# The 32 sample tokens' gated-linear-attention outputs, made in four groups of 32 array columns

**Trace summary.** One profiled execution on the slowest core, in us unless ns is written; L12 is line 12 of the kernel. 1 busy time (PEld: TensorE's weight loads), 2 busy tenths in 40 slices (PEclk: granted clock), 3 DMA queues, 4 the chain that ended last, 5 costly groups with the idle time before them and its releaser, 6 DMA issues.

```text
span 1284.4 us, 23701 instructions; the slowest of 8 cores (1279.7 to 1284.4 us)
## 1 busy us (share of the span) xinstructions
PE 1220.4 (95%) x8606; PEld 658.2 (51%) x8606; DVE 562.7 (44%) x947; ACT 558.7 (43%) x1143; POOL 93.6 (7%) x126
## 2 busy tenths in 40 slices
PE   2899999999999999999999999999999999999994
PEld 1565674554464455445544444456655555554442
DVE  3564442135424622561356455532245454555236
ACT  6565434145416631661453334421137364766222
POOL 0000010001000100010001111100000000000001
PEclk9999999999999999999999999999999999999997
DMA  8978684552855574485539999738644456546978
GB/s 250 192 155 148 130 110 97 66 64 85 132 67 66 142 123 62 85 169 78 64 102 190 188 183 187 140 52 132 82 56 76 58 67 93 66 75 128 152 141 276
DMA packets 110776, 151.90 MB, mean 118 GB/s; under 512 B 5448, under 2 KB 84872, under 8 KB 108440
## 3 DMA queue, kind: packets, MB, share of 16 engines
q0 software_dynamic: 84016, 88.65, 47.6%
q1 hardware_dynamic: 26360, 61.60, 17.7%
q10 hardware_dynamic: 288, 0.14, 0.0%
HBM read 193.58 MB, written 29.10 MB: 173 GB/s over the span
## 4 chain that ended last, share of the span: by engine, by line
PE 88%; DMA 4%; ACT 3%; issue 2%; DVE 1%; DVEq 0%; SPq 0%; POOL 0%; ACTq 0%; POOLq 0%
PE ps L344 28%; PE ps L702 17%; PE ps L520 9%; PE ps L647 7%; PE ps L439 3%; PE ps L407 3%; ACT arena L792 3%; PE ps L737 2%; PE ps L451 2%; DMA sb_wbuf<-w_in_a 2%; DMA arena<-xw 2%; PE ps L357 2%; PE ps L345 2%; PE ps L667 2%; PE ps L715 1%
## 5 line engine op out<-in xcount | busy, mean ns | idle before, releaser
L1116 DVE TENSOR_TENSOR arena<-ps,arena 128x512 f32<-128x512 f32 (+8 forms) x344 | 193.6, 569 | 483.1 <-PE ps L521 151.2
L344 PE MATMUL ps<-sb_wbuf,arena 128*128 128x512 bf16 (+1 forms) x1710 | 388.1, 379 | 0.0
L792 ACT ACTIVATE arena<-arena 128x512 bf16<-128x512 f32 (+9 forms) x363 | 263.8, 750 | 276.7 <-DVE arena L1116 209.2
L792 ACT ACTIVATE arena<-ps 128x512 bf16<-128x512 f32 (+9 forms) x343 | 176.4, 553 | 334.5 <-PE ps L345 105.4
L344 PEld LDWEIGHTS ps<-sb_wbuf,arena 128*128 128x128 bf16 (+1 forms) x1710 | 163.4, 98 | 199.6 <-issue 11.0
L702 PE MATMUL ps<-arena,sb_wbuf 128*128 128x384 bf16 (+1 forms) x1440 | 230.0, 313 | 0.0
L702 PEld LDWEIGHTS ps<-arena,sb_wbuf 128*128 128x128 bf16 x1440 | 138.4, 98 | 83.0 <-issue 12.0
L520 PE MATMUL ps<-arena,sb_wbuf 128*128 128x384 bf16 (+1 forms) x720 | 128.1, 330 | 0.0
L1116 DVE TENSOR_TENSOR arena<-ps,sb_gvec 128x512 bf16<-128x512 bf16 (+4 forms) x142 | 105.0, 777 | 46.8 <-PE ps L358 30.1
L1116 DVE TENSOR_TENSOR arena<-arena 128x1024 bf16<-128x1024 bf16 (+3 forms) x120 | 72.8, 613 | 62.5 <-ACT arena L792 58.5
L647 PE MATMUL ps<-sb_wbuf,arena 128*128 128x512 bf16 x432 | 99.1, 379 | 0.0
(11 more groups left out here) (114 smaller groups left out, 836.4 us busy)
## 6 DMA issues: line engine op xcount, KB each, us to landing
sb_wbuf<-w_in_a POOLq DMA_DIRECT2D x26, 1024.0 KB, 18.4
arena<-xw SPq DMA_DIRECT2D x16, 1024.0 KB, 11.2
sb_wbuf<-w_in_b POOLq DMA_DIRECT2D x16, 1024.0 KB, 15.9
arena<-xw SPq DMA_DIRECT2D x36, 256.0 KB, 8.6
sb_wbuf<-w_in_a POOLq DMA_DIRECT2D x16, 512.0 KB, 21.2
arena<-st_in SPq DMA_DIRECT2D x16, 512.0 KB, 14.2
ssamp<-arena SPq DMA_DIRECT2D x16, 512.0 KB, 3.1
sb_wbuf<-w_out_a POOLq DMA_DIRECT2D x8, 1024.0 KB, 20.7
```

What stands on the lines that cost most here:

```text
L344: e.matmul(psum[b][:T, 0:nco], lhsT=xTt[:, k, c0:c0 + T], rhs=wt[:, k, wc:wc + nco], start=k == 0, stop=False)
L792: return e.activation(out=out, in_=in_, func=func, **kw)
L1116: return e.tensor_tensor(out=out, in0=in0, in1=in1, op=op)
```

**Starting point.**

- time, median of 3 runs: 1286.34 us (1284.73 to 1306.43)
- span of the profiled execution, slowest core: 1284.4 us (all cores 1279.7 to 1284.4)
- TensorE busy: 1220.4 us, 95%
- VectorE, ScalarE, GpSimd busy: 562.7 us (44%), 558.7 us (43%), 93.6 us (7%)
- TensorE's share of the chain that ended last: 88%
- mean granted TensorE clock, all cores: 0.992 to 0.994 of full speed
- ScalarE's read of one sum of squares, 32 rows (after head 0): 0.18 us
- ScalarE's table load before the reciprocal root (after each head): 1.28 us

**Reference program.**

```python
def step(S, inp):                       # one chunk of tokens
    qc, kc, vc, gc = inp
    b = jnp.cumsum(gc, axis=2)
    o_inter = jnp.einsum('bhtd,bhde->bhte', qc * jnp.exp(b), S)
    ...
    scores = jnp.einsum('bhtd,bhsd,bhtsd->bhts', qc, kc, decay)
    o_intra = jnp.einsum('bhts,bhse->bhte', scores, vc)
    ...
    return S_new, o_inter + o_intra
...
o, S = gla_chunked(q, k, v, logg, s0)
o = rmsnorm(o, g_onorm.reshape(GLA_HEADS, GLA_DV))
o = o.reshape(B, L, GLA_VALUE_DIM).astype(h.dtype) * jax.nn.silu(r)
return h + o @ w_out, S.astype(s0.dtype)
```

**Patch.** The 8 state matmuls and the score matmul of slot 9 are each cut into four, one for each 128 of the 512 value columns. The four write to four groups of 32 PSUM partitions, by `tile_position=(0, 32 * q)`, so the output of slot 9 lies in 128 partitions x 128 columns instead of 32 x 512. ScalarE takes the sum of squares of slot 9 in four instructions, into four columns; VectorE adds these with a new `reduce_sum` (signal `ssq`, for which ScalarE now waits before the reciprocal root) and multiplies by the gate in four instructions.

```diff
@@ -180,7 +180,7 @@
         klm = A.alloc([128, 4, 256], BF16)
         els = A.alloc([128, 2, 32], F32)
         ebl = A.alloc([128, 2, 13], F32)
-        sso = [A.alloc([128, 10], F32) for _ in range(2)]
+        sso = [A.alloc([128, 14], F32) for _ in range(2)]
         rst = [A.alloc([128, 10], F32) for _ in range(2)]
         G0 = A.lo
         gq = A.alloc([128, 2, 1184], F32)
@@ -546,10 +546,18 @@
                     for j in range(4):
                         e.wait_ge(*at("sSb", h, j))
                         for dc in range(2):
-                            e.matmul(psum[b][:T, :], lhsT=qTm[:, j, dc, :], rhs=sSb[j][:, dc, :], start=j == 0 and dc == 0, stop=False)
+                            for q in range(4):
+                                e.matmul(psum[b][32 * q:32 * q + 32, 0:128], lhsT=qTm[:, j, dc, :], rhs=sSb[j][:, dc, 128 * q:128 * q + 128],
+                                         start=j == 0 and dc == 0, stop=False, tile_position=(0, 32 * q))
                 if i % 3 == 0:
                     e.wait_ge(*at("scm", h, min(i // 3, 2)))
-                e.matmul(psum[b][:T, :], lhsT=scm[:T, i, :T], rhs=v_s[:T, i, :], start=False, stop=True).then_inc(*done("o", h, i))
+                if i < 9:
+                    e.matmul(psum[b][:T, :], lhsT=scm[:T, i, :T], rhs=v_s[:T, i, :], start=False, stop=True).then_inc(*done("o", h, i))
+                else:
+                    for q in range(4):
+                        mm = e.matmul(psum[b][32 * q:32 * q + 32, 0:128], lhsT=scm[0:32, 9, 0:32], rhs=v_s[0:32, 9, 128 * q:128 * q + 128],
+                                      start=False, stop=True, tile_position=(0, 32 * q))
+                    mm.then_inc(*done("o", h, i))
                 freed[b] = ("p", h, i)
                 if 4 <= i < 8:
                     j = i - 4
@@ -949,11 +957,17 @@
                     e.wait_ge(*at("o", h, i))
                     if i:
                         e.wait_ge(*at("sq", h, i - 1))
-                    act(sqj[:T, :], psum[BANK["o", h, i]][:T, :], AF.Square, accum_out=sso[h % 2][:T, i:i + 1]).then_inc(*done("sq", h, i))
-                e.wait_ge(*at("sq", h, 9))
+                    if i < 9:
+                        act(sqj[:T, :], psum[BANK["o", h, i]][:T, :], AF.Square, accum_out=sso[h % 2][:T, i:i + 1]).then_inc(*done("sq", h, i))
+                    else:
+                        for q in range(4):
+                            ins = act(sqj[0:32, 128 * q:128 * q + 128], psum[BANK["o", h, i]][32 * q:32 * q + 32, 0:128], AF.Square,
+                                      accum_out=sso[h % 2][0:32, 10 + q:11 + q])
+                        ins.then_inc(*done("sq", h, i))
+                e.wait_ge(*at("ssq", h))
                 if h >= 2:
                     e.wait_ge(*at("og", h - 2, 9))
-                act(rst[h % 2][:], sso[h % 2][:], AF.Ln, scale=1.0 / 512, bias=EPS).then_inc(*done("rol", h))
+                act(rst[h % 2][:], sso[h % 2][:, 0:10], AF.Ln, scale=1.0 / 512, bias=EPS).then_inc(*done("rol", h))
                 e.wait_ge(*at("rol", h))
                 act(rst[h % 2][:], rst[h % 2][:], AF.Exp, scale=-0.5).then_inc(*done("ro", h))
 
@@ -1245,7 +1259,14 @@
                                 stt(Sf[:, h, dc, :], Sf[:, h, dc, :], ebl[:, dc, i - 1:i], psum[b][:, :], ALU.mult, ALU.add).then_inc(*done("T", h, i, dc))
                     e.wait_ge(*at("srt", h, i))
                     e.wait_ge(*at("sq", h, i))
-                    tt(v_s[:T, i, :], psum[BANK["o", h, i]][:T, :], srt[i % 2][:T, :], ALU.mult).then_inc(*done("p", h, i))
+                    if i < 9:
+                        tt(v_s[:T, i, :], psum[BANK["o", h, i]][:T, :], srt[i % 2][:T, :], ALU.mult).then_inc(*done("p", h, i))
+                    else:
+                        e.reduce_sum(out=sso[h % 2][0:32, 9:10], in_=sso[h % 2][0:32, 10:14], axis=AX.X).then_inc(*done("ssq", h))
+                        for q in range(4):
+                            c = slice(128 * q, 128 * q + 128)
+                            ins = tt(v_s[0:32, i, c], psum[BANK["o", h, i]][32 * q:32 * q + 32, 0:128], srt[i % 2][0:32, c], ALU.mult)
+                        ins.then_inc(*done("p", h, i))
                     if 4 <= i < 8:
                         j = i - 4
                         for dc in range(2):
```

**Estimate beforehand.** The prediction took TensorE to bound the kernel (95% busy), with a second chain beside it at each head's end. Its saving would not be kept; later transposes sum to 1.0 + 3 x 0.4 = +2.2 us, giving 1288 us, range 1283 to 1293.

**Effect.** Change in run time: +0.57%.

The changed kernel took 1293.39 us (median of 5 runs, 1291.22 to 1293.85). Against the kernel before the ratio is 1.0057, 95% interval [1.0042, 1.0072]: about 7.3 us slower (5.4 to 9.3, the ratio times 1286 us). The comparison leaves out slow executions, such as the one of 1306.43 us of the kernel before.

A forecast was written before the change was run, and what follows sets the result against it.

The forecast's parts named there:

- the forecast 2.2 us: Sum over the four heads: transposes 1.0 us later after the last head plus 3 x 0.4 us after heads 0 to 2.
- becomes idle time: After head 3 the transposes move back by the whole 1.0 us, and what TensorE saved is spent waiting for the scaling.
- The saving on TensorE: Slot 9's 32 new matmuls take about 0.55 us instead of 1.89; with 0.15 us from the score matmul, 1.5 us a head.
- The chain was forecast to grow: At each head's end, squares and the new sum make the scaling of the slots start about 1.0 us later.
- The four squares with their reads: On ScalarE after the gate's silus: four squares of 128 columns take about 1.45 us instead of 0.68.
- the sum with its handovers: On VectorE: the new sum and its two handovers add an estimated 0.35 us ahead of the table load.
- The transposes were to start later: On TensorE behind the scaling: 0.4 us later after heads 0 to 2, given 0.59 us of slack, and 1.0 after head 3.
- The forecast's way to a faster result: Table load ahead of the wait for the sum, squares costing little more: heads 0 to 2 keep 0.59 us each, about 1284.5 us.

**Why the prediction was wrong.**

The direction was right (slower), the size was not: 1288 us with a range to 1293 was forecast, 1293.39 us was measured, and the loss of about 7.3 us is more than three times the forecast 2.2 us.

**The main cause.** After each head the second chain (squares of slot 9, sum, reciprocal root, scaling) came later while TensorE came earlier; TensorE idled 1.55 to 3.08 us in between, and its clock then fell from 2.4 to 1.2 GHz after two or three of the four heads on each core. With the idle time filled by useless matmuls, and all else as changed, the clock stayed full and the kernel took 1.0023 times the time before instead of 1.0057: from the first state matmul of the sample slot to the second layer there were 547.4 us, against 545.0 before and 550.4 or 552.3 in the changed kernel. So about 3.0 to 4.9 of 5.4 to 7.3 us are the lower clock, the other 2.4 us are the later chain. The trace of the changed kernel gives the same split by itself: on core 7 the matmuls behind the transposes took 1.69, 1.41 and 1.69 us longer after the three heads with the lowered clock (4.8 us), the transposes started 0.26, 0.61, 0.35 and 0.92 us later after the four heads (2.1 us), and in head 1 TensorE has a new wait of 0.2 us for ScalarE (line 520): 7.1 of the 7.3 us.

**The step that failed** is the sentence that what TensorE saved "becomes idle time". It treated idle time as free: the forecast's sum has a term for the later chain and none for what TensorE does after the wait. Its own numbers give an idle time of 3.4 us after the last head (0.86 + 1.0 + 1.5) and 1.9 us after the others (0.4 + 1.5). Behind such waits the 15 matmuls after the transposes took up to 5.09 us instead of 3.40, so a lowered stretch costs up to 1.7 us, more than the 1.37 us that the change saves a head. The idle time of 0.86 us after the last head before had been followed by no lower clock, but the same trace had the warning elsewhere: in its first 190 us each core has one or two stretches at half the clock, on core 5 soon after an idle time of 0.82 us.

**The steps that held.**
- The saving on TensorE was forecast at 1.5 us a head. From the first state matmul of slot 9 to the next projection it went from 2.13 us (319.15 - 317.02) to 0.76 us (316.69 - 315.93): 1.37 us.
- The chain was forecast to grow by 1.0 us a head. From the silus to the scaling it grew by 0.86 us after head 0 (4.91 instead of 4.05 us); from the first state matmul of slot 9 to the scaling it grew by 0.9 us after heads 0, 2 and 3 and by 1.2 us after head 1. The four squares with their reads took 1.48 us (318.08 to 319.56; the first starts 0.27 us before its group's end, 316.96 + 1.39) for a forecast 1.45, the sum with its handovers 0.32 us (319.56 to 319.88) for 0.35.
- The transposes were to start later by 0.4 us after each of three heads and by 1.0 us after the last, 2.2 us in sum; they started 0.26, 0.61, 0.35 and 0.92 us later, 2.1 us. So the forecast had the direction for the right reason, and its sum lacks the lower clock.
- The forecast's way to a faster result, a table load on ScalarE ahead of the wait for VectorE's sum, did not happen: after head 0 the load starts at 319.88, the sum at 319.66.

That the lengthened chain, not the quartered matmuls, turned the saving into a loss is shown by two more runs. With the quartered matmuls and one square in place of four (which norms the sample tokens by a quarter of their columns) the kernel took 0.9975 times the time before. With the four squares and the sum but the old matmuls it took 1.0010 times, at the full clock after every head.

The Trainium skill, "TensorE: Matmul & The Clock Gate", section "What's actually happening", says that a gate passes half or all of the array's clock pulses, by how busy the engine has recently been, at 1.2 or 2.4 GHz. By that rule a wait of TensorE can cost more than its own length, and the trace agrees: the weight loads of the 512-column matmuls behind such a wait started 0.42 us apart (324.42 to 324.84), while at the full clock such a matmul takes 0.23 us on average (3.40 / 15).

What stays open is why the same idle time was followed by the lower clock on some cores and not on others (1.55 us after head 0: on two of eight), and why 2.7 us after the last head brought it on two cores of eight when state matmuls were left out, while 3.08 us brought it on all eight in the changed kernel. The length of the wait alone does not decide it: in the kernel before 0.82 us came ahead of a lowered stretch on core 5, and there 1.59 us (at 683.75) did not. No run here tells these apart.

**What to carry to other kernels.**

A saving on the engine that bounds a kernel is worth what the next wait leaves of it: first find the chain that the engine meets next, and how much slack it has (here 0.59 us after three heads, none after the fourth, for a saving of 1.37 us). Where an engine would come early and wait, count the wait and then, for TensorE, the work behind it, which may run at the lower clock; mean clock and busy share (95% in both kernels) hide it, and stretches of a few us behind each wait show it. A layout that splits a result into partition groups also splits everything that reads it: here one square became four and a sum, 0.86 us on the chain for 1.37 us off TensorE.

**What the runs showed that was not expected.**

- ScalarE's four squares of 32 x 128 started 0.25 us apart when all read the first 32 partitions, and 0.37 us apart when each read the next group of 32.
- The same holds for VectorE's four products, 0.86 us against 1.17 us. The Trainium skill, "VectorE: DVE Perf Modes", section "Two Vector instructions with no wait between them", says, as a model, that an instruction whose input starts in another group of 32 partitions than the last one from that memory is held until the earlier ones have finished; these two numbers agree.
- Useless matmuls in place of a wait made the changed kernel about 0.34% faster (1.0023 against 1.0057).
